# The low part of two of the eight head weight chunks is made on GpSimd instead of VectorE

**Profiler page.** One profiled execution on the slowest core, in us unless ns is written; L12 is line 12 of the kernel. 1 busy time (PEld: TensorE's weight loads), 2 busy tenths in 40 slices (PEclk: granted clock), 3 DMA queues, 4 the chain that ended last, 5 costly groups with the idle time before them and its releaser, 6 DMA issues.

```text
span 272.4 us, 3656 instructions
## 1 busy us (share of the span) xinstructions
PE 261.9 (96%) x1268; PEld 213.7 (78%) x1268; DVE 208.9 (77%) x333; ACT 137.0 (50%) x230; POOL 116.3 (43%) x71
## 2 busy tenths in 40 slices
PE   4999999999999999999999999999999999999991
PEld 1678777788888888888888888887888888888881
DVE  5788998799999976969969675824595568997454
ACT  5874556547187434492634723546836753102342
POOL 3410000376533433084366332337667966661340
PEclk9999999999999999999999999999999999999999
DMA  7999993498704551039563112532832782000034
GB/s 231 405 420 405 409 369 137 173 355 248 244 10 154 129 179 63 18 114 334 170 176 120 45 51 77 154 79 78 280 109 77 262 354 79 0 0 2 15 140 154
DMA packets 12596, 46.43 MB, mean 170 GB/s; under 512 B 1953, under 2 KB 2465, under 8 KB 11170
## 3 DMA queue, kind: packets, MB, share of 16 engines
q1 hardware_dynamic: 12288, 45.94, 48.3%
q10 hardware_dynamic: 290, 0.27, 0.3%
HBM read 39.90 MB, written 2.10 MB: 154 GB/s over the span
## 4 chain that ended last, share of the span: by engine, by line
PE 80%; DMA 7%; DVE 5%; issue 3%; ACT 2%; SPq 0%; POOL 0%; POOLq 0%; DVEq 0%; ACTq 0%
PE ps L1076 22%; PE ps L1077 22%; PE ps L1078 22%; DMA xt<-in_xcols 5%; DVE mod_junk L744 4%; PE ps L1247 4%; PE ps L1237 3%; PE ps L1225 3%; DMA xt<-in_x 2%; PE ps L1160 1%; ACT x_junk L324 1%; ACT h L393 1%; PE ps L1168 1%; PE ps L1167 1%; PE ps L1258 1%
## 5 line engine op out<-in xcount | busy, mean ns | idle before, releaser
L627 POOL TENSOR_TENSOR w_lo<-raw,w_hi 128x1024 fp32r<-128x1024 f32 x29 | 74.9, 2595 | 107.5 <-ACT w_hi L346 69.7
L1076 PE MATMUL ps<-h_lo,w_hi 128*128 128x512 f32 x200 | 79.2, 396 | 0.0
L1078 PE MATMUL ps<-h_hi,w_hi 128*128 128x512 f32 x200 | 78.0, 390 | 0.0
L1077 PE MATMUL ps<-h_hi,w_lo 128*128 128x512 f32 x200 | 78.0, 390 | 0.0
L1078 PEld LDWEIGHTS ps<-h_hi,w_hi 128*128 128x128 f32 x200 | 37.5, 188 | 8.0
L1076 PEld LDWEIGHTS ps<-h_lo,w_hi 128*128 128x128 f32 x200 | 37.6, 188 | 7.9
L1077 PEld LDWEIGHTS ps<-h_hi,w_lo 128*128 128x128 f32 x200 | 37.6, 188 | 7.3
L346 ACT ACTIVATE w_hi<-raw 128x1024 fp32r<-128x1024 f32 x29 | 30.4, 1051 | 4.3 <-DMA raw<-in_wslots 4.3
L744 DVE CUSTOM_DVE_ANT_0 mod_junk<-ada,c_bc,prm 128x1024 f32<-128x1024 f32 x16 | 24.4, 1525 | 1.1 <-DMA ada<-in_ada 0.2
L436 ACT ACTIVATE probs<-probs,rmin 128x384 f32<-128x384 f32 (+3 forms) x32 | 17.6, 551 | 12.7 <-DVE rmin L872 12.7
L882 DVE TENSOR_SCALAR probs<-probs,prec 128x384 f32<-128x384 f32 (+3 forms) x32 | 20.7, 708 | 0.3
(11 more groups left out here) (153 smaller groups left out, 485.2 us busy)
## 6 DMA issues: line engine op xcount, KB each, us to landing
raw<-in_wslots SPq DMA_DIRECT2D x33, 512.0 KB, 3.4
ada<-in_ada SPq DMA_DIRECT2D x11, 1024.0 KB, 11.0
raw<-in_whead SPq DMA_DIRECT2D x8, 448.0 KB, 10.7
xt<-in_x SPq DMA_DIRECT2D x4, 512.0 KB, 5.5
qd<-qt SPq DMA_DIRECT2D x16, 128.0 KB, 2.3
kd<-kt SPq DMA_DIRECT2D x16, 128.0 KB, 2.4
x<-in_x SPq DMA_DIRECT2D x4, 512.0 KB, 5.5
out<-x SPq DMA_DIRECT2D x3, 512.0 KB, 2.6
```

Of the source, the lines that this page charges most:

```text
L627: nc.gpsimd.tensor_tensor(lo, src[:, :], hi.bitcast(F32), ALU.subtract).then_inc(s_lo, 1)
L1076: nc.tensor.matmul(o, a_hi, b_lo, start=start, stop=False)
L1077: nc.tensor.matmul(o, a_lo, b_hi, start=False, stop=False)
L1078: return nc.tensor.matmul(o, a_hi, b_hi, start=False, stop=stop)
```

**Timings so far.**

| what | value |
|---|---|
| time, median of 3 runs | 274.14 us (273.47 to 274.62) |
| the profiled execution's own time | 274.24 us |
| its span | 272.4 us |
| TensorE busy (matmul) | 261.9 us, 96% |
| VectorE busy | 208.9 us, 77% |
| GpSimd busy | 116.3 us, 43% |
| TensorE from first matmul of chunk 4 to that of chunk 5 | 35.60 to 40.59 us |
| granted TensorE clock over the span | 0.998 |

**Task.**

```python
mod = jax.nn.silu(c) @ w_ada + b_ada
shift, scale, gate = jnp.split(mod, 3, axis=-1)
h = rmsnorm(x, g_norm) * (1.0 + scale[:, None, :]) + shift[:, None, :]
proj = h @ w_in                      # q, k, v, z_attn, b_g, c_g, h_c, z_conv
y_attn = rmsnorm(moba_attention(rope(q), rope(k), v), g_attn_out) * silu(z_attn)
y_conv = rmsnorm(b_g * conv3(c_g * h_c), g_conv_out) * silu(z_conv)
y = jnp.concatenate([y_attn, y_conv], axis=-1) @ w_out
return rmsnorm(x + gate[:, None, :] * y, g_final)
```

**Patch.** For j = 4 and j = 6 the subtraction that makes w_lo moves from VectorE's program to GpSimd's, with a semaphore of its own. GpSimd starts each when ScalarE has made that chunk's w_hi and the buffer is free. The load of raw weights and TensorE wait for whichever engine makes the chunk. The operation, its 128x896 operands and all else stay.

```diff
+        hw_lo_pool = sem("hw_lo_pool")
...
+        ON_POOL = (4, 6)
+
+        def low_made(j):
+            mine = [i for i in range(j + 1) if (i in ON_POOL) == (j in ON_POOL)]
+            return (hw_lo_pool if j in ON_POOL else hw_lo), len(mine)
...
                 if 3 <= r < KT + 3:
-                    sp.wait_ge(hw_lo, r - 2)
+                    sp.wait_ge(*low_made(r - 3))
...
+            for j in ON_POOL:
+                pool.wait_ge(hw_hi, j)
+                pool.wait_ge(chunk_done, j - 3)
+                nc.gpsimd.tensor_tensor(w_lo[j % 4][:, 0:HEAD_W], raw_place(j)[0][:, 0:HEAD_W],
+                                        w_hi[j % 4][:, 0:HEAD_W].bitcast(F32), ALU.subtract).then_inc(hw_lo_pool, 1)
...
-                dve.wait_ge(hw_hi if j else hw_hi0, j if j else 2)
-                nc.vector.tensor_tensor(w_lo[j % 4][:, 0:HEAD_W], raw_place(j)[0][:, 0:HEAD_W],
-                                        w_hi[j % 4][:, 0:HEAD_W].bitcast(F32), ALU.subtract).then_inc(hw_lo, 1)
+                if j not in ON_POOL:
+                    dve.wait_ge(hw_hi if j else hw_hi0, j if j else 2)
+                    nc.vector.tensor_tensor(w_lo[j % 4][:, 0:HEAD_W], raw_place(j)[0][:, 0:HEAD_W],
+                                            w_hi[j % 4][:, 0:HEAD_W].bitcast(F32), ALU.subtract).then_inc(hw_lo, 1)
...
-                pe.wait_ge(hw_lo, j + 1)
+                pe.wait_ge(*low_made(j))
```

**Outcome.** Run time went up by 1.2%.

With the change the kernel takes 277.26 us (276.65 to 278.69) against 274.38 us (273.47 to 274.63) for the kernel before in the same comparison. The ratio is 1.0124, with a 95% interval of 1.0101 to 1.0146: slower by about 3.4 us by the ratio, 2.9 us by the medians. The profiled execution has a span of 274.9 us.

The account below looks back on a forecast made before the run. The head was taken as paced by a VectorE and ScalarE loop, TensorE close behind. Gain about 0 and holds of 2 x 1.9 = 3.8 us gave 277.9 us against about 274.1 us, range 276.0 to 279.6 us.

Parts of the forecast that it names:

- GpSimd holds VectorE: Second mod_half of chunks 4 and 6: VectorE held until GpSimd's operation ends, some 2.1 us, read from rq's 2.28 us.
- The gain of zero: VectorE before h_lo, chunks 4 and 6: without its 1.08 us subtraction it only waits longer for h; gain about 0.
- The mis-sized term: Chunks 4 and 6: GpSimd needs about 2.2 us, so the second mod_half, h_hi and TensorE come about 1.9 us later each.
- the milder outcome: Chunks 4 and 6: GpSimd let in only after both mod_half, holding work that has slack; half of 3.8 us.
- No way back: TensorE after the held chunks: no slack to win the delay back, as it is busy nearly all the time afterwards.

**Why the prediction was right.**

The forecast was a loss of 3.8 us, because GpSimd's subtraction would hold VectorE's second `mod_half`, the sum that ScalarE's h_hi and then TensorE wait for in each chunk. The measured loss is 2.9 us by the medians (277.26 against 274.38 us) and 3.4 us by the ratio of 1.0124.

**The main cause.** VectorE's `mod_half` and GpSimd's subtraction, which both read SBUF, didn't run side by side. In chunks 4 and 6 the second `mod_half` was held until GpSimd was done and took 2.90 and 2.91 us in place of 1.28 us, 3.25 us together. The four chunks concerned became 3.23 us longer, and the rest of the kernel took the same time (222.50 us before, 222.59 us after). An extra GpSimd subtraction at the same moments, with nothing moved off VectorE and nothing in the head waiting for it, made the kernel 2.5 us slower (276.61 against 274.13 us) with `mod_half` at 2.53 and 2.47 us. So the cost is the collision and not the move.

**What was held.** The forecast read from the trace of before that GpSimd holds VectorE, and that was right: rq, an addition with all operands in SBUF, took 2.28 us beside GpSimd's subtractions and 0.69 us without, and m, a product that reads PSUM and SBUF, kept its 0.69 us. `mod_half` has two SBUF inputs and behaves like rq. The Trainium skill, page "SBUF — State Buffer", section "SBUF: two separate sides", states this as an exclusive lock on a port pair that VectorE, with two SBUF inputs, shares with a GpSimd operation that reads SBUF: the one that starts first keeps it for its whole instruction, and the other blocks. The traces agree in both directions: `mod_half` was held to 2.90 us by GpSimd, and GpSimd's second subtraction, begun 0.21 us after a `mod_half`, took 2.99 us in place of the 2.11 us that it took when started after both `mod_half`.

**The gain of zero.** The forecast said that VectorE, without the subtraction, would only wait longer for ScalarE before h_lo, its last operation of a chunk. With the two subtractions left out altogether the kernel took 274.27 us against 274.13 us (ratio 0.9987 to 1.0022), and the time freed turned up as waits for ScalarE's h: 1.10 us in chunk 4, where there had been none, and 2.02 us in place of 1.01 us in chunk 6.

**The mis-sized term.** 1.9 us per chunk were forecast, and 1.62 us measured. The forecast gave GpSimd 2.2 us, starting between the two `mod_half`, and doesn't say how it came from there to 1.9 us. By the rows of before, 2.2 us from the end of the first `mod_half` of chunk 4 (33.11 us) would reach 2.05 us past the start of the second (33.26 us). In the changed kernel GpSimd ended 1.97 us after the first `mod_half`, and so 1.82 us after the start of the second, which then ended 1.08 us later and not 1.28 us: 1.82 + 1.08 - 1.28 = 1.62 us. So GpSimd took some 0.2 us less of VectorE's time than was forecast, and another 0.20 us of the held `mod_half` fell before the end of GpSimd's record. Whether its start passes while it is held, or GpSimd lets go before its record ends, is not shown.

**The moment decides.** The forecast named, as the milder outcome with half of the loss, 1.9 us, GpSimd being let in after both `mod_half`. It was not so by itself: in chunk 4 the second started 0.15 us after the first had ended (32.44 and 32.29 us), and GpSimd got in between. With GpSimd made to wait for both, 1.05 us of loss were left (275.18 against 274.13 us), from h_lo being held for 0.75 us in chunk 4 and 0.10 us in chunk 6; the milder outcome, too, was forecast too dear.

**No way back.** TensorE idled 1.54 and 1.88 us before chunks 4 and 6, against no wait and 0.25 us before, and won none of it back, as forecast: from h_hi of chunk 7 to the end the kernels took 222.59 and 222.50 us.

**What to carry to other kernels.**

Before work goes from VectorE to GpSimd, look at what VectorE does at that moment: if it has two SBUF inputs, as `mod_half`, rq and h_lo have here, and GpSimd's operation reads SBUF, the two run one after the other. If VectorE's is on the path that paces the stage, nearly all of GpSimd's time is added to it (here 1.62 us for an operation of 1.97 us). Look also at whether VectorE has a wait behind the work that leaves; here 1.09 us of work in each of two chunks had none of its time on the path, so nothing could be gained. A hold of this kind is booked as busy time, so look for it in single durations beside GpSimd's records and not in a list of waits; the line's median and maximum hardly changed here (1.28 and 3.40 us in both kernels).

**What the runs showed that was not expected.**

The held `mod_half` ended 1.08 to 1.09 us after GpSimd's record in all six cases (the changed kernel, the kernel before with an extra GpSimd subtraction, and one with only half of the columns moved to GpSimd, two chunks each), and the one of 3.40 us in the kernel before ended 1.08 us after one as well. With GpSimd made to wait for both `mod_half`, the held h_lo ended 0.55 and 0.54 us after it, against 0.69 us alone. So once that distance is known for an operation, the cost of a hold can be read from the end of GpSimd's record.

GpSimd's records are no measure of its work: a subtraction of 448 columns beside `mod_half` lasted 2.02 us and one of 896 columns, started after both `mod_half`, 2.11 us, as the first contains the wait for VectorE. Counted from the end of the VectorE operation that held it, GpSimd took 1.97 and 1.98 us for 896 columns in the changed kernel and 1.01 us for 448.

GpSimd's subtraction of 128x896 took 1.68 us with one tile as both inputs (in the kernel with the extra subtraction) and 2.23 us with two different ones, each in chunk 4 and begun 0.1 to 0.3 us before VectorE's first `mod_half` ended. Why it is shorter was not tried.
